# A two-layer transformer on one Trainium2 core: router logits from the residual, kept tokens by tile, quartered refills for two products

## The chip, the core and the metric

The kernel runs as one program on one core of a Trainium2 chip. The metric is the device time of an execution in microseconds; lower is better. Five engines work side by side, each with its own instruction queue: TensorE (PE: products and transposes into PSUM banks), VectorE (DVE), ScalarE (ACT), GpSimd (POOL), and SyncE (SP), which here only issues DMA transfers. They meet by semaphores. A queue is in order: an instruction that waits holds all that are behind it.

## The reference

All data are float32, S = 256 tokens, D = 1024 features, two layers. A layer is a mixer (layer 0: latent attention, MLA; layer 1: sparse attention, NSA) and a mixture of 16 experts, each followed by a layer norm of `alpha * x + y`.

```python
x = layer_norm(DN_ALPHA * x + mixer(x), ln1_g[i], ln1_b[i])
y = hier_moe(x, ...)
x = layer_norm(DN_ALPHA * x + y, ln2_g[i], ln2_b[i])

def hier_moe(xt, wg, bg, we, be, w1, w3, w2):
    pg = softmax(xt @ wg + bg)                # 4 groups, the best one is taken
    le = (xt @ we[best group]) + be           # its 4 experts, the best two are taken
    gate = one_hot(expert_id) * (top_v * pg_top)
    for e in range(16):
        y = y + gate[:, e:e+1] * ((silu(xt @ w1[e]) * (xt @ w3[e])) @ w2[e])
```

## The kernel before

Tokens are held in two tiles of 128 rows (`x_tok[:, t, :]`, t = 0, 1), and transposed as `xT`. Both lie in one SBUF tensor, `tokens`: columns 0 to D are tile 0, D to 2D tile 1, the rest is xT.

**Weights.** The matrices of the experts (w1, w3, w2, of 2 MiB, 2.1 MB, each) stream from HBM through a ring of ten slots, 48 of them a layer. SyncE issues a refill as soon as the product that last used the slot is done (`free(name)`, which waits on the PSUM bank that this product filled). Nine slots are weight memory or work memory; slot 9 (`TOKENS_SLOT`) is the `tokens` tensor itself, which the experts no longer need once every token has been gathered, so its first refill waits for the readers of x and xT. Slot 8 lies where the gain and the shift of the norm stand, and is free when tile 1 is normed. The two slots that pair 0's w1 leaves are refilled in quarters (`parted`, `part_of_tile`), each as the product has used its rows; the ones that its w3 leaves are refilled whole. The list order of the issues is written out in `experts(l)` of the SyncE program.

**Experts in pairs.** The tokens of an expert, up to 64, are gathered to the columns of `xe`. A pair of experts runs as products of 64 stationary columns each into the halves of a bank: h1 (w1), h3 (w3), transposes of the hidden rows, then w2 in two halves, whose rows the scatter product of the next pair adds into the banks `moe_y`. These banks are begun by `alpha_x`, a product of alpha times the identity with x. All products of the pairs are on line 938.

**Routing.** Ahead of the pairs, for each tile: the rows are normed (DVE), transposed (PE, L816), copied to xT (ACT or DVE), multiplied with the router weights (`routed_tile_logitsT`, L855; `tile_logits`, L863); DVE picks group and experts (`route`), PE counts places (`list_positions`, L871 and L873; `expert_positions`, L879 to L882), DVE makes a selection matrix (`picks`), and PE gathers with it (L891). `keep_clock` products (L807) compute nothing; they fill a gap in TensorE's work. The order on PE is written out in `rest_of_projection` (routing of tile 0, between the products of the output projection, L838) and `experts`; the order on DVE in `mixed`.

**Kept tokens.** If an expert has more than 64 tokens, the rest is computed after the pairs by `rest_of_tokens`, which needs xT again. So xT is saved to HBM (`xT_kept`) by a DMA of ACT's queue before slot 9 is refilled, and SyncE waits for it:

```python
filled(sp, f"gather{l}03")
sp.wait_ge(xT_saved, 16 * (l + 1))
for cols in (slice(0, D), slice(NT * D, SLOT)):
    sp.dma_start(slot_view(s)[:, :, cols], src[:, :, cols]).then_inc(slot_loaded[s], 16)
filled(sp, f"gather{l}13")
```

The reload happens only if the count of such tokens is over zero; in the profiled execution it doesn't run.

## Time and profile before

| | |
|---|---|
| median of 3 runs | 741.98 us (741.78 to 743.35) |
| the profiled execution, its own time | 741.65 us |
| its span | 739.8 us |
| TensorE busy | 712.0 us, 96% |
| HBM traffic | 240.38 MB, mean 325 GB/s |
| layer 0: last projection product, first expert product, end of the pairs | 115, 133.4, 339 us |
| layer 1: the same | 503, 521.5, 727 us |

Busy times overlap between engines; a busy TensorE is not one at its peak. "L938" is line 938 of the kernel before. A row of waits names who waited, then `<-` and whose work ended the wait. DMA transfers run on 16 engines that all queues share. A float32 product is recorded as two matmul records.

### The profile page before, as it was taken

How to read it: one execution, taken by the hardware profiler on the slowest of the kernel's cores; microseconds unless marked ns; L12 is line 12 of the kernel's file. 1: busy time of each engine (PE TensorE's matmuls, PEld its weight loads, DVE VectorE, ACT ScalarE, POOL GpSimd, SP SyncE). 2: the span in 40 equal slices, each digit the busy share in tenths (PEclk: the TensorE clock that was granted, in tenths of full speed). 3: DMA queues.
4: the chain of work that ended last, by engine and by line, in shares of the span. 5: the costliest groups of instructions: out<-in, count | busy, mean ns of one | idle time of the engine just before them, and what ended most of it. 6: DMA issues, size and time to landing. Idle time of an engine off the chain costs nothing.

```text
span 739.8 us, 9045 instructions
## 1 busy us (share of the span) xinstructions
PE 712.0 (96%) x3418; PEld 368.7 (50%) x3418; DVE 218.4 (30%) x765; ACT 143.7 (19%) x387; POOL 20.4 (3%) x38
## 2 busy tenths in 40 slices
PE   9999999999999998999999999999999999998995
PEld 8875546433333332335888866646433333332331
DVE  0256546312101210205001388536312101210205
ACT  0106602211101110100101278602211101110100
POOL 1210000000000000001100000000000000000000
PEclk9999999999999999999999999999999999999998
DMA  8993147999999999998985330147999999999992
GB/s 328 411 423 139 36 192 274 351 431 425 430 426 427 429 429 427 425 379 314 384 315 201 114 115 2 23 205 287 351 431 427 428 429 425 427 430 429 426 375 77
DMA packets 33003, 240.38 MB, mean 325 GB/s; under 512 B 2640, under 2 KB 4992, under 8 KB 21056
## 3 DMA queue, kind: packets, MB, share of 16 engines
q1 hardware_dynamic: 31296, 232.86, 77.3%
q0 software_dynamic: 1376, 4.84, 1.7%
q10 hardware_dynamic: 288, 2.10, 0.7%
q8 instruction: 29, 0.48, 0.3%
q14 instruction: 14, 0.11, 0.0%
HBM read 236.64 MB, written 3.15 MB: 324 GB/s over the span
## 4 chain that ended last, share of the span: by engine, by line
PE 82%; DMA 10%; DVE 6%; issue 1%; ACT 0%; SPq 0%; DVEq 0%
PE bank L938 38%; DMA tokens<-in_moe_w 9%; PE bank L1221 7%; PE bank L838 7%; PE bank L957 6%; PE bank L1071 3%; PE bank L1051 2%; PE bank L891 2%; PE bank L1360 1%; PE bank L1239 1%; PE bank L1297 1%; PE bank L986 1%; PE bank L1124 1%; PE bank L1305 1%; DVE work L2012 1%; PE bank L1173 1%
## 5 line engine op out<-in xcount | busy, mean ns | idle before, releaser
L938 PE MATMUL bank<-weight_slots,work 128*64 128x512 f32 x960 | 210.4, 594 | 1.9 <-DVE work L1832 1.1
L938 PEld LDWEIGHTS bank<-weight_slots,work 128*64 128x64 f32 x960 | 68.5, 137 | 138.8 <-issue 137.2
L938 PE MATMUL bank<-work 128*64 128x512 f32 x448 | 130.1, 601 | 6.5 <-DMA tokens<-in_moe_w 5.4
L1386 ACT ACTIVATE work<-bank 128x256 f32<-128x256 f32 (+5 forms) x104 | 48.7, 494 | 248.6 <-PE bank L991 152.5
L938 PEld LDWEIGHTS bank<-work 128*64 128x64 f32 x448 | 40.4, 139 | 91.3 <-issue 89.7
L1825 DVE TENSOR_TENSOR work<-work,bank 128x512 f32<-128x512 f32 x16 | 11.0, 688 | 217.5 <-PE bank L938 217.5
L938 PE MATMUL bank<-tokens,work 128*64 128x512 f32 x128 | 59.5, 620 | 0.0
L838 PE MATMUL bank<-weight_slots,work 128*128 128x512 f32 x128 | 59.4, 603 | 0.0
L1221 PE MATMUL bank<-tokens,weight_slots 128*128 128x256 f32 x256 | 55.7, 379 | 0.0
L957 PE MATMUL bank<-work 128*128 128x512 f32 x112 | 53.8, 606 | 0.0
L1221 PEld LDWEIGHTS bank<-tokens,weight_slots 128*128 128x128 f32 x256 | 48.6, 190 | 6.8 <-issue 0.2
L1461 ACT ACTIVATE work<-bank 128x512 f32<-128x512 f32 x16 | 9.6, 597 | 137.0 <-PE bank L938 137.0
L1840 DVE COPY work<-bank 128x512 f32<-128x512 f32 x16 | 11.1, 692 | 82.5 <-PE bank L938 82.5
L838 PEld LDWEIGHTS bank<-weight_slots,work 128*128 128x128 f32 x128 | 22.8, 190 | 23.9 <-issue 23.6
L957 PEld LDWEIGHTS bank<-work 128*128 128x128 f32 x112 | 19.2, 190 | 25.7 <-issue 25.7
L1573 ACT ACTIVATE work<-work,nsa_small 128x256 f32<-128x256 f32 (+1 forms) x64 | 28.1, 447 | 4.1 <-DVE nsa_small L2012 4.1
L1071 PE MATMUL bank<-work,weight_slots 128*128 128x256 f32 x104 | 23.4, 381 | 0.0
L1386 ACT ACTIVATE work<-work 128x512 f32 (+2 forms) x30 | 19.1, 635 | 21.4 <-issue 19.0
L1071 PEld LDWEIGHTS bank<-work,weight_slots 128*128 128x128 f32 x104 | 19.6, 190 | 3.8 <-issue 1.4
L761 POOL TENSOR_TENSOR small<-small 128x1 f32<-128x1 f32 (+1 forms) x9 | 7.1, 794 | 511.0 <-DVE small L1613 507.3
L2012 DVE CUSTOM_DVE_ANT_0 work<-bank,work 128x256 f32<-128x256 f32 (+1 forms) x64 | 18.4, 353 | 2.3 <-PE bank L1297 2.3
L1051 PE MATMUL bank<-tokens,weight_slots 128*128 128x256 f32 x80 | 18.2, 385 | 0.3 <-DMA weight_slots<-in_mla_w_in 0.2
(205 smaller groups left out, 630.4 us busy)
## 6 DMA issues: line engine op xcount, KB each, us to landing
weight_slots<-in_moe_w SPq DMA_DIRECT2D x52, 2048.0 KB, 21.8
work<-in_moe_w SPq DMA_DIRECT2D x28, 2048.0 KB, 23.8
tokens<-in_moe_w SPq DMA_DIRECT2D x6, 2048.0 KB, 29.0
weight_slots<-in_moe_w SPq DMA_DIRECT2D x16, 512.0 KB, 11.1
weight_slots<-in_moe_w SPq DMA_DIRECT2D x8, 1024.0 KB, 33.0
weight_slots<-in_nsa_w_in SPq DMA_DIRECT2D x4, 2048.0 KB, 18.8
weight_slots<-in_mla_w_o SPq DMA_DIRECT2D x2, 2048.0 KB, 32.8
weight_slots<-in_nsa_w_o SPq DMA_DIRECT2D x2, 2048.0 KB, 15.2
```

Of the source, the lines that this page charges most:

```text
L838: ins = pe.matmul(bk(nm)[:, :], oT[:, k, t * P:(t + 1) * P], w[:, k % 4, half * NB:(half + 1) * NB], start=(k == 0), stop=(k == KD - 1))
L891: ins = pe.matmul(bk(nm)[:, (k % 2) * S:(k % 2 + 1) * S], x_tok[:, t, k::KD], pick[:, t, :], start=True, stop=True)
L938: ins = pe.matmul(out[CAP * x:CAP * (x + 1), :], src(x, k), ws[x][:, k, cols], start=(k == 0), stop=(k == chunks - 1))
L957: ins = pe.matmul(bk(nm)[:, :], scatT_f[p % 2][:, t * P:(t + 1) * P], ye[:, half * NB:(half + 1) * NB], start=False, stop=False, skip_grou ...
L1051: ins = pe.matmul(bk(f"latT{c}")[:, 0:S], cols, xT[:, k, :], start=(k == 0), stop=(k == KD - 1))
L1071: ins = pe.matmul(bk(nm)[:, u * S:(u + 1) * S], w[:, c0 + u * P:c0 + (u + 1) * P], latT3[:, first + c, :], start=(c == 0), stop=(c == len( ...
L1221: ins = pe.matmul(out, w[:, k, c0:c0 + P], xT[:, k, :], start=(k == 0), stop=(k == KD - 1))
L1386: return act.activation(out, in_, ACT.Copy)
L1573: act.activation(s[:, c0:c1], s[:, c0:c1], ACT.Exp, bias=v4d["nm"][:, h, t, b:b + 1], scale=-1.0, accum_out=v4d["z"][:, h, t, b:b + 1]).th ...
L1825: drain(dve.tensor_tensor(hid, silu, bk(h3)[:, :], ALU.mult), h3)
L1840: drain(copy(ye[:, NB:2 * NB], bk(y1)[:, :]), y1)
L2012: ins = dve.tensor_tensor_reduce(n_s[h % NSA_SCORE_BUFS][:, c0:c0 + w], bk(nm)[:, p0:p0 + w], dist[:, t * P:t * P + w], float(slopes[h]), ...
```

## The change

The router logits are taken from the residual instead of the normed rows. With `h = (r - mean) * rstd * gain + shift` and router weights W, `h @ W + b` is `rstd * (r @ (gain * W)) - rstd * mean * sum(gain * W) + sum(shift * W) + b`. DVE scales the router weights by the gain once (`router_sides`; gain and shift come feature by feature in a new input, `norm_fm`), PE makes the two column sums (`router_sums`), and PE transposes the rows of the residual before DVE norms them in place, now in two steps (`centred`, `scaled`) with the routing between.

- Projection and routing are reordered on PE: tile 0's place products stand before the last projection products, tile 1's transposes behind one gather quarter; eight `keep_clock` products in one place become three and three in two; the two `alpha_x` products of tile 1 move from before the gathers of tile 1 to behind the h3 product of pair 0.
- On DVE the loads of register values (`kept`, `at0`) stand before the residual of tile 1's second half, `places` before it too, and the second half of tile 1 is scaled after its routing.
- Instead of xT, x is kept (`x_kept`), each tile by a DMA of POOL's queue once it is normed; `rest_of_tokens` loads x and transposes it.
- SyncE refills slot 9 in three pieces: the xT columns after the logits product of tile 1, the first D columns after the alpha products of tile 0, the columns D to 2D after all quarters and after the alpha products of tile 1.
- The slots left by pair 0's w3 are refilled in quarters too.

```diff
-ROUTE_FILL = 8
+LOGIT_FILL = 3
+LIST_FILL = 3
-FIRST_PRODUCTS = tuple(f"h1.{l}.0" for l in range(DEPTH))
+FIRST_PRODUCTS = [tuple(f"{h}.{l}.0" for h in ("h1", "h3")) for l in range(DEPTH)]
...
-                    if (p, w, what, x) == parted[0]:
-                        for h in range(PARTS):
-                            if h < PARTS - 1:
-                                sp.wait_ge(first_rows_used, (PARTS - 1) * l + h + 1)
-                            else:
-                                filled(sp, f"h1.{l}.0")
-                            for t in parted:
-                                part_of_tile(t, h)
+                    if (p, w, what, x) == parted[0][0]:
+                        for i, group in enumerate(parted):
+                            for h in range(PARTS):
+                                if h < PARTS - 1:
+                                    sp.wait_ge(first_rows_used[i], (PARTS - 1) * l + h + 1)
+                                else:
+                                    filled(sp, FIRST_PRODUCTS[l][i])
+                                for t in group:
+                                    part_of_tile(t, h)
+                        sp.wait_ge(x_saved[1], 16 * (l + 1))
+                        sp.wait_ge(tokens_weighed, l + 1)
+                        cols = slice(D, NT * D)
+                        sp.dma_start(slot_view(TOKENS_SLOT)[:, :, cols], src[:, :, cols]).then_inc(slot_loaded[TOKENS_SLOT], 16)
...
-                        filled(sp, f"gather{l}03")
-                        sp.wait_ge(xT_saved, 16 * (l + 1))
-                        for cols in (slice(0, D), slice(NT * D, SLOT)):
-                            sp.dma_start(slot_view(s)[:, :, cols], src[:, :, cols]).then_inc(slot_loaded[s], 16)
-                        filled(sp, f"gather{l}13")
-                        cols = slice(D, NT * D)
+                        filled(sp, f"logitsT{l}1")
+                        cols = slice(NT * D, SLOT)
+                        sp.dma_start(slot_view(s)[:, :, cols], src[:, :, cols]).then_inc(slot_loaded[s], 16)
+                        sp.wait_ge(x_saved[0], 16 * (l + 1))
+                        filled(sp, f"gather{l}03")
+                        sp.wait_ge(first_weighed, l + 1)
+                        cols = slice(0, D)
                         sp.dma_start(slot_view(s)[:, :, cols], src[:, :, cols]).then_inc(slot_loaded[s], 16)
...
+                pool.dma_start(norm_fm, a["norm_fm"][l]).then_inc(router_loaded, 16)
...
+            def roots_and_tokens(l):
+
+                for t in range(NT):
+                    inverse_root(1 + NT * 2 * l + t, rstd[:, t:t + 1], var_eps[:, t:t + 1])
+                    normed(pool, 2 * l, t)
+                    cols = slice(t * D, (t + 1) * D)
+                    pool.dma_start(x_kept[:, cols], x_t[:, cols]).then_inc(x_saved[t], 16)
...
-                project(kind, 1, 0, range(KD))
-                tile_transposes(xname, 2 * l, 0)
+                pe.wait_ge(router_summed, l + 1)
+                may_fill(pe, f"router_sums{l}")
+                fill(pe.matmul(bk(f"router_sums{l}")[:, 0:2 * NRP], ones[:, :], column_sums, start=True, stop=True), f"router_sums{l}")
+                project(kind, 1, 0, (0, 1))
+                for q in (0, 1):
+                    drained(pe, f"{kind}_y{q}")
+                tile_transposes(xname, 0)
+                project(kind, 1, 0, (2, 3))
+                routed_tile_logitsT(l, xname, 0)
+                project(kind, 1, 0, (4,))
+                tile_logits(l, 0)
+                project(kind, 1, 0, (5, 6, 7))
                 project(kind, 1, 1, (0, 1))
-                pe.wait_ge(router_loaded, 32 * (l + 1))
-                routed_tile_logitsT(l, xname, 0)
-                project(kind, 1, 1, (2,))
-                tile_logits(l, 0)
-                project(kind, 1, 1, (3, 4, 5))
-                pe.wait_ge(ones_set, 1)
                 list_positions(l, 0)
-                project(kind, 1, 1, (6, 7))
+                expert_positions(l, 0)
+                project(kind, 1, 1, range(2, KD))
 
             def experts(l, xname):
-                expert_positions(l, 0)
-                gather(l, 0, (0, 1))
-                alpha_x(l, 0)
-                tile_transposes(xname, 2 * l, 1)
-                gather(l, 0, (2,))
+                gather(l, 0, (0,))
+                for q in (2, 3):
+                    drained(pe, f"{('mla', 'nsa')[l]}_y{q}")
+                tile_transposes(xname, 1)
+                gather(l, 0, (1,))
                 routed_tile_logitsT(l, xname, 1)
-                gather(l, 0, (3,))
+                keep_clock(LOGIT_FILL, 5)
                 tile_logits(l, 1)
-                alpha_x(l, 1, (0,))
-                keep_clock(ROUTE_FILL, 0)
+                gather(l, 0, (2, 3))
+                alpha_x(l, 0, (0,))
+                keep_clock(LIST_FILL, 0)
                 list_positions(l, 1)
                 expert_positions(l, 1)
-                alpha_x(l, 1, (1,))
+                alpha_x(l, 0, (1,))
                 gather(l, 1)
...
                     elif not p:
+                        alpha_x(l, 1)
                         pe.wait_ge(over_ready, l + 1)
...
+            def router_sides(l):
+
+                dve.wait_ge(router_loaded, 48 * (l + 1))
+                wide = [P, KD, NRP]
+                st(dve.tensor_tensor(shifted_w, rw, bc(shift_fm.unsqueeze(2), wide), ALU.mult))
+                st.wait()
+                st(dve.tensor_tensor(rw, rw, bc(gain_fm.unsqueeze(2), wide), ALU.mult))
+                st(dve.tensor_reduce(column_sums[:, NRP:], shifted_w.rearrange("p k c -> p c k"), AX, ALU.add))
+                st.wait()
+                dve.tensor_reduce(column_sums[:, 0:NRP], rw.rearrange("p k c -> p c k"), AX, ALU.add).then_inc(router_summed, 1)
...
+                router_sides(l)
                 for half in range(2):
                     residual(name, 0, half)
-                layer_norm(2 * l, 0)
+                variance(2 * l, 0)
+                side_terms(l)
+                centre_residual(xname, 0)
+                logit_terms(l, 0)
+                for c in range(2):
+                    scaled(0, c)
+                route(l, 0)
                 residual(name, 1, 0)
-                route(l, 0)
                 picks(l, 0)
-                residual(name, 1, 1)
-                layer_norm(2 * l, 1)
                 places(l, 0)
-                xT_copy(xname, 3)
                 drained(dve, f"place{l}0")
                 kept = [dve.value_load(starts[0:1, 2 * NE + x:2 * NE + x + 1], min_val=0, max_val=CAP) for x in range(2)]
                 at0 = dve.value_load(starts[0:1, 1:2], min_val=0, max_val=P)
+                residual(name, 1, 1)
+                variance(2 * l, 1)
+                centre_residual(xname, 1)
+                logit_terms(l, 1)
+                scaled(1, 0)
                 route(l, 1)
+                scaled(1, 1)
                 picks(l, 1)
                 places(l, 1)
```

## Rows read from the trace of the kernel before

**Rows 1.** The page: TensorE busy; memory traffic in 40 slices of 18.5 us.
```profile
PE 712.0 (96%) x3418; PEld 368.7 (50%) x3418; DVE 218.4 (30%) x765; ACT 143.7 (19%) x387; POOL 20.4 (3%) x38
...
GB/s 328 411 423 139 36 192 274 351 431 425 430 426 427 429 429 427 425 379 314 384 315 201 114 115 2 23 205 287 351 431 427 428 429 425 427 430 429 426 375 77
```

**Rows 2.** Who waited for whom, TensorE: us in total, times, longest.
```profile
PE bank L938 <- DMA tokens<-in_moe_w: 5.4, 2, 2.7
PE bank L986 <- DVE work L1825: 2.8, 4, 0.9
...
PE bank L816 <- DVE tokens L1630: 1.2, 2, 0.6
```

**Rows 3.** The chain that ended last: start us, us, what.
```profile
88.70 16.51 PE bank L838 x38
...
250.09 7.04 PE bank L938 x32
257.52 34.90 DMA tokens<-in_moe_w
292.56 8.46 PE bank L938 x32
```

**Rows 4.** Stretches: engines' busy us (instructions), granted clock, DMA share, GB/s.
```profile
116.50:134.30 17.80, 16.90 (x95) 12.87 (x96) 10.37 (x42) 5.77 (x13) 0.98 (x1) 1.00 0.96 391
134.30:138.00 3.70, 3.70 (x20) 1.28 (x18) 3.02 (x19) 0.31 (x2) 0.00 (x0) 1.00 0.48 137
138.00:147.40 9.40, 9.40 (x46) 3.01 (x42) 1.14 (x5) 1.88 (x2) 0.00 (x0) 1.00 1.01 388
147.40:290.00 142.60, 140.78 (x622) 50.44 (x622) 23.17 (x56) 16.62 (x30) 0.00 (x0) 1.00 1.01 428
292.00:294.00 2.00, 1.45 (x4) 0.60 (x6) 0.00 (x0) 0.00 (x0) 0.00 (x0) 0.50 1.04 442
522.50:526.00 3.50, 3.50 (x20) 1.22 (x18) 2.85 (x18) 0.31 (x2) 0.00 (x0) 1.00 0.45 116
```

**Rows 5.** SyncE's issues, first mixture: start us, us, queue, line, out<-in.
```profile
115.09 0.80 SPq L630 DMA_DIRECT2D weight_slots<-in_moe_w  x2
119.82 0.33 SPq L630 DMA_DIRECT2D work<-in_moe_w  x1
135.64 0.80 SPq L681 DMA_DIRECT2D tokens<-in_moe_w  x2
```

**Rows 6.** Who waited for whom, SyncE's queue, whole execution.
```profile
SPq L679 <- DMA xT_kept<-tokens: 30.6, 2, 15.4
```

**Rows 7.** Timeline of TensorE: start us, us, line, what, count, [idle before].
```profile
114.90 0.29 PE L879 MATMUL bank<-small,const 128*128 128x16 f32 x2
...
117.35 1.88 PE L824 MATMUL bank<-tokens,const 128*128 128x512 f32 x4
...
124.82 1.95 PE L807 MATMUL bank<-ones 128*128 128x128 f32 x16
127.06 0.36 PE L871 MATMUL bank<-small,const 128*128 128x16 f32 x2 [0.29 <-DVE small L1695]
...
133.38 13.95 PE L938 MATMUL bank<-weight_slots,work 128*64 128x512 f32 x64
...
149.73 2.80 PE L938 MATMUL bank<-work 128*64 128x512 f32 x12 [0.57 <-DVE work L1832]
```

**Rows 8.** Timeline of DVE (VectorE), the same columns.
```profile
115.10 0.69 DVE L1651 SCALAR_TENSOR_TENSOR tokens<-tokens,bank 128x512 f32<-128x512 f32 x1 [0.30 <-PE bank L838]
...
116.87 1.41 DVE L1618 SCALAR_TENSOR_TENSOR tokens<-tokens,small,work 128x512 f32<-128x512 f32 x2
...
124.08 0.18 DVE L1670 TENSOR_TENSOR small<-bank,small 128x24 f32<-128x24 f32 x1 [2.35 <-PE bank L863]
...
126.67 0.24 DVE L1695 SCALAR_TENSOR_TENSOR small<-const,small 128x16 f32<-128x16 f32 x1
```

**Rows 9.** DMA issues by line: count, KB each, median us to landing.
```profile
tokens<-in_x POOLq DMA_DIRECT2D x1, 1024.0 KB, 9.9
```

133 lines of the change are left out of this document (87 added, 46 removed).

## The prediction, as it went on record

> **What bounds the kernel now.** I read the page first, then who waited for whom, then the chain, then the bytes per stretch, and only then the instructions between the projection and the first expert product. TensorE is busy for 712 of 739.8 us [rows 1], so at first sight only TensorE work counts. But the slices show memory traffic at some 428 GB/s all through both mixtures [rows 1], and the longest wait of TensorE is not on an engine: L938 waits twice, 2.7 us each, for a weight tile in `tokens` [rows 2]. The reader should then look at the chain: it leaves TensorE at 257.5, runs through a transfer of 34.9 us and comes back at 292.56 [rows 3], and L938's second wait is the like of it in the second mixture. A transfer that is issued 35 us before it lands stands behind about 15 MB, or seven tiles of 2.1 MB, so the slot had been free for long and it is the stream of weights that is late. Its rate agrees: 428 GB/s without a break from 147.4 to 290 [rows 4]. A pair of experts takes TensorE some 25 us (48 products of 0.43 us and the scatters and transposes between them) and six tiles, 12.6 MB, which is 29.4 us of stream, so each pair eats up lead that was built before the mixture, and the lead is gone in pair 6. After the wait the product pair takes 8.46 us instead of 7.04 [rows 3], with a granted clock of 0.50 of full speed, the 1.2 GHz level, in the two microseconds behind TensorE's idle stretch [rows 4].
>
> So each mixture has two limits close to each other. TensorE's own work would end it 2.7 + 1.4 = 4.1 us earlier. The stream allows almost nothing of that: the four tiles behind the late one, 8.4 MB at 428 GB/s, take 19.6 us and are in at about 312.1, and TensorE starts on the last two of them at about 312.4 (8.46 us of products, then some 4.3 of scatters and transposes, then 7.04), so some 0.3 us of play is left. **What the change does to the time is mainly what it does to the stream of weights between 115 us and the late tile; TensorE's gain is spent in the same wait.**
>
> **Where the stream loses time before.** Up to 115 us it has nothing to fetch, as its first refills wait for the last projection product [rows 5]; that stays. From 116.5 to 134.3 it moves three tiles and the 1 MB copy `xT_kept` at 391 GB/s. Then it runs dry: 137 GB/s from 134.3 to 138, that is 3.7 x (1 - 137/428) = 2.5 us lost, and 3.5 x (1 - 116/428) = 2.6 us in the second mixture [rows 4]. The reason stands in SyncE's queue: it waits 30.6 us, half of it in each mixture, for the copy of xT to land before it may refill slot 9 at 135.64 [rows 5, 6], and the quarters of the slots of pair 0's w1 are queued behind that, although the first quarter was free at 133.38 + 1.75 = 135.1 [rows 7]. From 138 to 147.4, when mostly quarters move, the rate is 388 GB/s with the DMA engines fully busy: 9.4 x (1 - 388/428) = 0.9 us lost for 3.65 MB.
>
> **The change, part by part.**
>
> Projection. One product of 64 columns (`router_sums`) and the place products of tile 0 (0.4 us before, behind the projection [rows 7]) now stand ahead of the last projection product; against that the first `list` product no longer waits 0.4 us for DVE. The second list shows the like of that wait, 0.29 us: the member starts at 126.67, the product at 127.06 [rows 8, 7]. DVE takes the residual of tile 0's second half when its product is done, at about 98.3 in both orders (22 of the 38 records of 0.43 us from 88.70 on [rows 3]); now PE transposes the residual at about 100.2, four records later, instead of the normed rows at 105.2, DVE centres it in place (1.4 us), forms the terms (four small operations of about 0.2 us), scales (1.4), is through at about 104.5 and has the logits at about 104.7. Members follow 2.6 + 0.2 us after the logits are taken up [rows 8], at about 107.5, while PE reaches the list product at about 108.9. So the last projection product ends at 115.1 as before, within 0.2 us, and so do the first refills. DVE's four operations on the router weights (some 0.4 us each at 256 columns, an estimate from the 0.69 us of 512 [rows 8]) lie in its wait for the projection; if that cover were gone they would cost 1.6 us. The third small load in `load_router` is issued by POOL in a stretch where POOL waits for DVE; without that cover it would be one issue, under 1 us.
>
> Between projection and first product, 115.1 to 133.38. Out of TensorE's path go the place products of tile 0 (0.4), two of eight fillers (0.5 of 1.95), the wait for the normed tile 1 (0.6), the wait for the member (0.3) [rows 2, 7] and two alpha products (1.7 of the row's 1.88 [rows 7]): 3.5 us, first product at about 129.9. The two alpha products go between h3 and the overflow product of pair 0. There they cover the wait for DVE L1825, 2.8 us in four places [rows 2], but DVE's reduction and the transposes now come after them: 1.7 + 0.15 + 0.55 + 0.8 = 3.2 us from the end of h3 to w2 instead of the 2.4 from 147.3 to 149.73 [rows 7]. TensorE's net gain is 3.5 - 0.8 = 2.7 us a mixture. The register loads of DVE move into its wait for the last projection product, 115.1 against 111.4 when DVE is through with tile 0's places; if they took all of these 3.7 us and more, the residual of tile 1 would start late by the rest, and with it everything in (d) below.
>
> Stream. (a) Half of the kept copy (0.52 MB, tile 0) leaves at about 105, when the stream is idle, and lands by 115 if it takes the 9.9 us of the POOL load of x [rows 9]; only tile 1's half is moved in the busy stretch. That saves 0.52 MB / 428 GB/s = 1.2 us. (b) The xT part and the first D columns of slot 9 are free when their readers are done, about 118.7 and 125.2, no copy to wait for. SyncE now has three tiles (6.3 MB), 1.6 MB of slot 9 and 0.5 MB of the copy, 8.4 MB or 19.6 us from 116.7 on, so until 136.3, and the first quarter of w1 is free at 129.9 + 1.75 = 131.6. The gap closes: 2.5 us. (c) The w3 slots of pair 0 are refilled in quarters too. They aren't needed early, the stream is backed up by then; what they bring is rows of 4 KB: 4.2 MB at the rate of the quarters cost 0.9 x 4.2 / 3.65 = 1.0 us more. (d) Slot 8's refill is behind the norm of tile 1, whose second half is now scaled after the routing. From the residual at 115.1: 1.4 with the statistics and 0.4 for the variance, transposes done at 117.0, centring 1.4, terms 0.5, scale 0.7, routing 2.8, scale 0.7 [rows 8], sum about 123.3 instead of 119.8 [rows 5]. The two tiles ahead of it last until 126.5; with 1.6 us from issue to flow that leaves 1.6 us of cover. Behind this waiting instruction stand slot 9 and all quarters.
> Sum per mixture: 2.5 + 1.2 - 1.0 = 2.7 us earlier at the late tile, two mixtures 5.4 us.
>
> The Trainium skill speaks against (c): DMA: Bandwidth & Descriptors, "Measured" under Bandwidth and "Anatomy of one DMA", want transfers of 1 MiB or more and give a fixed 2.0 us a DMA beside bytes/436. Eight quarters take the place of two transfers; were that cost paid in line, six more DMAs would take 12 us a mixture, and the change would lose. The same page's specifications call 512 bytes enough for line rate; by that the quarters would cost nothing and the sum be 3.7 us a mixture. The trace lies near the second: quarters of 512 KB ran at 388 GB/s against 428 [rows 4]. Read as a price of a transfer and not of its rows, that is 0.9 us for some eight of them, 0.7 us for six more and 3.0 us for the sum, which is inside the forecast.
>
> What TensorE makes of it: it gains 2.7 us too, so its wait at the late tile stays at 2.7 us and the slow clock behind it stays. Slot 9 could wait earlier now: its last columns are issued only after the second alpha product (about 145.5), behind 8.4 MB of quarters, and land at about 160 to 161.5; h3 of pair 1 wants them at about 160.8. A wait of up to 1 us there would be taken from the later one.
>
> **The rivals.**
> A. The quarters cost nothing and the stretch from 116.5 also runs faster, since half the copy is gone (it lost 17.8 x (1 - 391/428) = 1.5 us; half of that back): 2.5 + 1.2 + 0.8 + 0.3 of play = 4.8 a mixture, 732.1 us. For it: DMA engines at 1.01 busy say little about bytes. Against: the quarters' rate in both mixtures.
> B. The gap closes only in part or opens in another place: the quarters cost double (2.0) and slot 8's refill comes 2.6 us late, so 1.0 us more idle: 2.5 + 1.2 - 2.0 - 1.0 = 0.7 a mixture, 740.2 us. It has the long DVE order for it, with 1.6 us of cover.
> C. Slower: the decision chain of tile 1 holds SyncE's queue. If the second scaled half comes later than 123.3 + 1.6 + 2.7 = 127.6, every further microsecond idles the stream with all behind it; 6 us late would give 741.65 + 2 x 1.7 = 745 us. Needed is a wait of over 4.3 us in a chain of which I count each step; only the transposes and the logits' product come from another engine.
> D. The stream isn't the limit, and the wait for the late tile goes with TensorE's gain passed on in full: 2 x (2.7 + 4.1) = 13.6 us, 728.1 us. Against it stand the 34.9 us from issue to landing [rows 3].
>
> **How the numbers follow.** The sum is made against the profiled execution, 741.65 us (span 739.8); the median of the runs is 741.98. 741.65 - 5.4 = 736.2 us. Chances: forecast (734 to 738.5) 0.58, A 0.15, B 0.15, C 0.06, D 0.02, and 0.04 for a stream gain that is eaten to nothing, 740.2 to 743. The bounds of A and B, 732.1 and 740.2, make the range and leave out some 0.2. Faster by over 0.2% (1.5 us, about what can be told from no change here) holds for the forecast, A, D and most of B: 0.87; within 0.2%: 0.06; slower: 0.07.
>
> **What would show it.** DMA rate without a gap between 117 and 147 and like it in the second mixture; the first expert product at about 129.9; the late tile still in `tokens`, with a wait of 2 to 3.5 us split perhaps with h3 of pair 1; the end of each mixture 2.7 us earlier, not 6.8. Wrong would be a dip at about 127 (B, C), a rate of 428 in the quarters (A), or no wait for a tile at all (D).

## The result: 734.6 us, 1.2% less time, and the profile after

| | before | changed |
|---|---|---|
| median of 4 runs | 742.66 us (741.78 to 743.70) | 734.60 us (732.62 to 734.98) |
| ratio to before, 95% interval | | 0.9883 [0.9864, 0.9902] |
| the profiled execution, its own time | 741.65 us | 734.98 us |
| its span | 739.8 us | 733.2 us |

The change saves 8.1 us by the medians. The forecast was 736.2 us, 5.4 us less than before; the range of 732.1 to 740.2 holds the result.

The profiled execution of the changed kernel is one of the longer ones of its kind, and part of what it differs from before has nothing to do with the change. So I measure each mixture by itself, from TensorE's first record of the last stretch of the projection to its first instruction behind the last scatter (first mixture), and to its last scatter (second). TensorE's timeline of the kernel before at the two ends of the first mixture (start us, us, engine, line, what, count):

```profile
88.63 6.71 PE L838 MATMUL bank<-weight_slots,work 128*128 128x512 f32 x15
...
342.83 3.06 PE L807 MATMUL bank<-ones 128*128 128x128 f32 x26
```

The same view of the changed kernel, both ends with the places between them that the prediction spoke of:

```profile
91.16 9.71 PE L868 MATMUL bank<-weight_slots,work 128*128 128x512 f32 x22
...
131.92 13.95 PE L975 MATMUL bank<-weight_slots,work 128*64 128x512 f32 x64
...
149.26 7.09 PE L975 MATMUL bank<-work 128*64 128x512 f32 x32 [0.57 <-DVE work L1925]
...
290.83 0.61 PE L975 MATMUL bank<-work 128*64 128x512 f32 x1 [1.90 <-DMA tokens<-in_moe_w]
...
310.53 4.94 PE L975 MATMUL bank<-weight_slots,work 128*64 128x512 f32 x22 [1.27 <-DMA weight_slots<-in_moe_w]
...
341.22 3.06 PE L836 MATMUL bank<-ones 128*128 128x128 f32 x26
```

The first mixture takes 342.83 - 88.63 = 254.2 us before and 341.22 - 91.16 = 250.1 us after. The second takes 727.32 - 477.68 = 249.6 and 720.67 - 474.90 = 245.8 us: 4.1 + 3.9 = 8.0 us, which is the difference of the medians. The rest of the profiled execution is 2.5 us longer ahead of the first mixture (91.16 against 88.63) and 1.2 us shorter in the attention stage between the mixtures (341.22 to 474.90 is 133.7 us, 342.83 to 477.68 is 134.9), in code that the diff leaves alone. TensorE's granted clock accounts for most of both. Each kernel has one spell of 3.4 us at half the clock where the other has none, which costs 1.7 us. A stretch of the changed kernel and one of the kernel before (busy us of each engine with instructions, granted clock, DMA share, GB/s):

```profile
32.00:34.00 2.00, 2.00 (x6) 1.64 (x5) 0.00 (x0) 0.00 (x0) 0.00 (x0) 0.50 1.00 399
```

```profile
422.00:424.00 2.00, 2.00 (x6) 1.55 (x6) 1.27 (x3) 0.63 (x1) 0.00 (x0) 0.50 0.90 385
```

Each lies within a spell at 1.2 GHz; a second profiled execution of the changed kernel has no such stretch ahead of the first mixture, and starts its projection stretch at 88.72 us.

The page of the changed kernel gives TensorE 706.7 us of busy time, 96%. Its traffic in 40 slices, which answers to [rows 1]:

```profile
GB/s 319 415 381 198 1 259 213 406 417 428 427 426 429 427 429 426 426 390 306 386 328 198 132 128 3 7 253 252 411 420 426 427 429 426 427 429 427 427 380 76
```

Who waited for whom, TensorE (us in total, times, longest), which answers to [rows 2]:

```profile
PE bank L975 <- DMA tokens<-in_moe_w: 4.1, 2, 2.2
PE bank L975 <- DMA weight_slots<-in_moe_w: 2.4, 2, 1.3
```

The wait for a tile in `tokens` is shorter, 1.9 and 2.2 us instead of 2.7 each, and a second wait stands behind it, 1.3 and 1.1 us for a tile in `weight_slots`. The wait for DVE's reduction (L1825 before, L1918 now) comes twice instead of four times, 1.7 us in all instead of 2.8: in pair 0 of each mixture the alpha products cover it. The wait of the transposes for the normed tile 1 is no longer among the rows.

Parts of the chain that ended last, which answers to [rows 3]:

```profile
271.53 38.87 DMA weight_slots<-in_moe_w
310.53 7.09 PE bank L975 x32
```

The chain still goes through a transfer that is issued 38.9 us before it lands (39.5 in the second mixture), so it is still the stream that is late, but the products behind it take 7.09 us and no longer 8.46. At 163.35 the chain names slot 9's refill, issued at 148.23 and landed after 15.0 us, as the releaser of pair 1's h3; the timeline shows no idle time there of over 0.1 us. In the second profile of this kernel TensorE waits 0.4 us at the same place.

SyncE's issues in the first mixture, which answer to [rows 5]:

```profile
117.63 0.80 SPq L643 DMA_DIRECT2D weight_slots<-in_moe_w  x2
125.95 0.33 SPq L643 DMA_DIRECT2D work<-in_moe_w  x1
126.33 0.43 SPq L699 DMA_DIRECT2D tokens<-in_moe_w  x1
...
133.90 14.22 SPq L669 DMA_DIRECT2D weight_slots<-in_moe_w  x16
148.23 1.03 SPq L686 DMA_DIRECT2D tokens<-in_moe_w  x1
```

The copy is no longer among the waits of the queue (15.4 us a mixture [rows 6]); its halves are issued by POOL and land after 7.3 us, as the row of DMA issues says:

```profile
x_kept<-tokens POOLq DMA_DIRECT2D x4, 512.0 KB, 7.3
```

Now the stretches of the first mixture. Times of the two kernels are compared by what has passed since SyncE issued the first refills (115.09 before, 117.63 after). Before, the stretches that [rows 4] do not have:

```profile
116.50:125.47 8.97, 8.36 (x51) 6.10 (x51) 5.26 (x19) 3.90 (x7) 0.98 (x1) 1.00 0.92 378
125.47:134.30 8.83, 8.54 (x46) 6.77 (x46) 5.11 (x24) 1.87 (x6) 0.00 (x0) 1.00 0.99 404
...
147.40:155.10 7.70, 6.61 (x34) 2.81 (x36) 3.38 (x10) 2.24 (x4) 0.00 (x0) 1.00 1.04 430
```

And after:

```profile
119.03:128.00 8.97, 8.95 (x62) 7.22 (x61) 7.74 (x33) 4.17 (x8) 1.13 (x2) 1.00 0.93 393
128.00:136.83 8.83, 8.83 (x40) 5.46 (x42) 5.38 (x26) 2.18 (x8) 0.00 (x0) 1.00 0.99 399
136.83:140.53 3.70, 3.70 (x20) 1.16 (x18) 0.98 (x4) 1.40 (x2) 0.00 (x0) 1.00 1.00 414
140.53:149.93 9.40, 8.83 (x42) 3.62 (x40) 1.72 (x4) 0.87 (x2) 0.00 (x0) 1.00 1.03 413
149.93:157.63 7.70, 7.70 (x38) 2.60 (x36) 2.44 (x7) 1.86 (x3) 0.00 (x0) 1.00 1.02 408
165.00:290.00 125.00, 123.93 (x544) 44.30 (x540) 19.09 (x45) 14.25 (x25) 0.00 (x0) 1.00 1.01 428
290.00:294.00 4.00, 3.17 (x16) 1.40 (x18) 0.00 (x0) 0.00 (x0) 0.00 (x0) 1.00 1.00 426
```

| us since the first refills | before, GB/s | after, GB/s | more weights after, MB | worth at 428 GB/s |
|---|---|---|---|---|
| 1.4 to 19.2 | 378, 404 (1.05 MB of it the copy) | 393, 399 (0.52 MB of it the copy) | 0.62 | 1.4 us |
| 19.2 to 22.9 | 137 | 414 | 1.02 | 2.4 us |
| 22.9 to 32.3 | 388 | 413 | 0.24 | 0.5 us |
| 32.3 to 40 | 430 | 408 | -0.17 | -0.4 us |

That is 1.7 MB or 4.0 us, with each copy counted whole in the first row. The late tile in `tokens` ends TensorE's wait 292.56 - 115.09 = 177.5 us after the first refills before and 290.83 - 117.63 = 173.2 us after: 4.3 us earlier. What the queue of the refills had moved by then, counted from the first refills, is nearly the same amount in both kernels (queue: packets, MB, share of the 16 engines), first before, then after:

```profile
q1 hardware_dynamic: 6103, 72.21, 97.6%
```

```profile
q1 hardware_dynamic: 6961, 72.11, 99.4%
```

The 0.10 MB between them are the 0.2 to 0.3 us that the four stretches leave over.

### The profile page after: what moved, and what is told of

Its sections match the earlier page's. It is cut to its first block, busy times and chain, and to the rows that moved or that the text cites. A ratio compares the mean times of both kernels' runs of the same rounds, so it can differ in the third digit from the quotient of the medians.

```text
span 733.2 us, 9071 instructions
## 1 busy us (share of the span) xinstructions
PE 706.7 (96%) x3414; PEld 368.0 (50%) x3414; DVE 222.9 (30%) x783; ACT 144.1 (20%) x389; POOL 22.1 (3%) x44
## 4 chain that ended last, share of the span: by engine, by line
PE 80%; DMA 14%; DVE 4%; SPq 1%; issue 1%; ACT 0%; DVEq 0%
PE bank L975 36%; DMA weight_slots<-in_moe_w 11%; PE bank L868 8%; PE bank L1267 8%; PE bank L994 5%; PE bank L1116 3%; PE bank L922 2%; DMA tokens<-in_moe_w 2%; PE bank L1096 2%; PE bank L1407 1%; DVE work L2105 1%; PE bank L1285 1%; DMA weight_slots<-in_mla_w_in 1%; PE bank L1169 1%; PE bank L1344 1%; PE bank L1218 1%
## 5 line engine op out<-in xcount | busy, mean ns | idle before, releaser
L975 PE MATMUL bank<-work 128*64 128x512 f32 x448 | 127.1, 594 | 5.4 <-DMA tokens<-in_moe_w 4.1
L975 PEld LDWEIGHTS bank<-work 128*64 128x64 f32 x448 | 39.5, 137 | 87.6 <-issue 86.0
L1918 DVE TENSOR_TENSOR work<-work,bank 128x512 f32<-128x512 f32 x16 | 11.0, 688 | 215.5 <-PE bank L975 215.5
L975 PE MATMUL bank<-tokens,work 128*64 128x512 f32 x128 | 56.5, 595 | 0.0
L994 PEld LDWEIGHTS bank<-work 128*128 128x128 f32 x112 | 19.2, 190 | 25.7 <-issue 25.7
L1116 PE MATMUL bank<-work,weight_slots 128*128 128x256 f32 x104 | 25.0, 399 | 0.0
L782 POOL TENSOR_TENSOR small<-small 128x1 f32<-128x1 f32 (+1 forms) x9 | 5.5, 610 | 481.5 <-DVE small L1661 478.4
L1433 ACT ACTIVATE tokens<-bank 128x512 f32<-128x512 f32 x11 | 6.0, 595 | 66.8 <-PE bank L844 66.8
```

What stands on the lines that cost most here:

```text
L975: ins = pe.matmul(out[CAP * x:CAP * (x + 1), :], src(x, k), ws[x][:, k, cols], start=(k == 0), stop=(k == chunks - 1))
L994: ins = pe.matmul(bk(nm)[:, :], scatT_f[p % 2][:, t * P:(t + 1) * P], ye[:, half * NB:(half + 1) * NB], start=False, stop=False, skip_grou ...
L1116: ins = pe.matmul(bk(nm)[:, u * S:(u + 1) * S], w[:, c0 + u * P:c0 + (u + 1) * P], latT3[:, first + c, :], start=(c == 0), stop=(c == len( ...
L1433: return act.activation(out, in_, ACT.Copy)
L1918: drain(dve.tensor_tensor(hid, silu, bk(h3)[:, :], ALU.mult), h3)
```

## The experiments

The theory was: the length of a mixture is set by the stream of weights, and the gain is work that the stream could do earlier (the gap closed, half the copy out of the way), while the quarters cost less than was forecast. The rivals: TensorE's own shorter way to the first product brought the gain; or the quarters themselves brought it; or the slow clock, which is missing behind the late tile. Each kernel below was timed in turns with the kernel before on the same chip; its median stands beside the ratio. The lengths of the two mixtures are taken as above from each profile:

| kernel | median us | ratio [95%] | first mixture | second |
|---|---|---|---|---|
| before | 742.3 to 742.7 | 1 | 254.2 | 249.6 |
| changed, first runs | 734.60 | 0.9883 [0.9864, 0.9902] | 250.1 | 245.8 |
| changed, again | 733.24 | 0.9881 [0.9857, 0.9906] | 250.2 | 245.5 |
| `fill12` | 734.19 | 0.989 [0.9868, 0.9913] | 249.9 | 245.5 |
| `fill24` | 737.62 | 0.9936 [0.9915, 0.9958] | 251.6 | 247.2 |
| `w3_whole` | 733.28 | 0.9881 [0.9855, 0.9907] | 250.2 | 245.2 |
| `late_first` | 735.01 | 0.9902 [0.9884, 0.9921] | 250.3 | 246.1 |
| `hold` | 743.76 | 1.002 [1.0005, 1.0034] | 254.0 | 249.2 |
| `no_store1` | 732.40 | 0.9858 [0.9841, 0.9875] | 248.8 | 244.3 |
| `before_no_copy` | 739.67 | 0.9958 [0.9944, 0.9972] | 253.0 | 248.0 |
| `before_no_copy_w3_quarters` | 738.22 | 0.9939 [0.9918, 0.9959] | 252.1 | 246.1 |
| `early_halves` | 730.41 | 0.9836 [0.9822, 0.9851] | 248.5 | 243.6 |
| `early_halves_2` | 729.40 | 0.9823 [0.9803, 0.9842] | 247.5 | 242.8 |

**The changed kernel again**, without an edit, on the chip of the next three kernels.

> The changed kernel itself, beside the others on the same chip, as the measure for them. Both theories: 0.988 to 0.990 of the kernel before.

It gave 733.24 us, and mixtures of the same length as the first profile to 0.3 us, though its stages around them differ. So the lengths of the mixtures can be compared to some 0.3 us, whole executions only to a microsecond or more.

**More work for TensorE.** Filler products are put behind the scatter of pair 1, a place where TensorE's queue has nothing else to wait for; 12 take 2.7 us, 24 take 5.4 us.

```diff
                     if p and not last:
                         scatter(p - 1, 0)
+                        if p == 1:
+                            keep_clock(12, 2)
```

> The changed kernel with 12 products that compute nothing (24 records, some 2.8 us) behind the first scatter product of pair 1 in each mixture. Stream theory: TensorE waits 1.9 and 1.3 us for late tiles in the first mixture of the changed kernel and 2.2 and 1.1 in the second, so up to 3.2 us of such work is free: within 0.6 us of the changed kernel, and the two waits together fall from 3.2 to about 0.4 us. TensorE theory (the gain of the change is the shorter path from the projection to the first product): 5.6 us slower.

> As the run with 12 such products, but 24 (some 5.5 us a mixture). Stream theory: 2 x (5.5 - 3.2) = 4.6 us slower than the changed kernel and no wait for a tile is left. TensorE theory: 11 us slower.

With 12, the mixtures keep their length (249.9 and 245.5), so 2.7 us of TensorE's work a mixture are free. TensorE's waits show where it went; of the waits for weights of the experts only this row is left:

```profile
PE bank L975 <- DMA weight_slots<-in_moe_w: 1.4, 2, 0.8
```

With 24, no wait for an expert tile is left at all, and the mixtures grow by 1.5 and 1.7 us (against the changed kernel of the same chip). So of 5.4 us 3.7 to 3.9 were free. That is TensorE's distance from its own limit, a little more than the 1.9 + 1.3 us of waits that its rows show. A theory by which TensorE's work sets the time needs some +5 us for the first of these kernels and +11 for the second; they gave +1.0 and +4.4. It falls.

**The w3 slots refilled whole**, all else as changed.

```diff
-FIRST_PRODUCTS = [tuple(f"{h}.{l}.0" for h in ("h1", "h3")) for l in range(DEPTH)]
+FIRST_PRODUCTS = [(f"h1.{l}.0",) for l in range(DEPTH)]
```

> The changed kernel with the slots of pair 0's w3 refilled whole again. If quarters cost what the prediction took (1.0 us a mixture), it is 2.0 us faster than the changed kernel. If they cost next to nothing, as the 410 to 414 GB/s of that stretch in the changed kernel say (0.3 us), it is within 0.8 us of it. If the early quarters are what closes the gap, it is slower and the trace shows the stream running dry near 148.

The time is that of the changed kernel: 733.28 against 733.24 us, with 250.2 and 245.2 us for the mixtures. Its stretch from 32.3 to 40 us after the first refills:

```profile
148.14:155.84 7.70, 7.70 (x38) 2.60 (x36) 2.44 (x7) 1.86 (x3) 0.00 (x0) 1.00 1.03 422
```

The two stretches ahead of it run at 412 GB/s each, against 414 and 413 with quarters. Only this last one differs, 422 against 408, by 7.7 x (422 - 408) = 0.11 MB or 0.25 us. The late tile in `tokens` ends TensorE's wait 173.1 and 172.7 us after the first refills, against 173.2 and 173.4 with quarters, so the quarters may cost the stream 0.1 to 0.7 us a mixture; in the time, six transfers more or less a mixture don't show. This refutes the size of the term that charged 1.0 us for these quarters, and also the rival by which they alone brought the gain.

It also answers the slow clock. In the first mixture TensorE waits 2.2 us for the late tile, and a stretch behind it runs at half the clock:

```profile
289.50:292.50 3.00, 3.00 (x10) 1.20 (x8) 0.00 (x0) 0.00 (x0) 0.00 (x0) 0.50 1.00 426
```

The mixture is as long as without it (250.2 us against 250.1 and 250.2): what TensorE loses there it does not wait at the tile after the next. So the missing slow clock didn't bring the gain.

**The first product late.** Sixteen more filler products ahead of the gather of tile 1 delay the whole first pair.

```diff
                 alpha_x(l, 0, (1,))
+                keep_clock(16, 0)
                 gather(l, 1)
```

> The changed kernel with 16 products that compute nothing (some 3.6 us) ahead of the gathers of tile 1, so that the first expert product starts as late after the last projection product as before the change. Stream theory: the first quarter comes free just as the work ahead of it in the stream runs out, and some 3.9 us a mixture of TensorE's time were free in the run with 24 such products; within 1 us of the changed kernel in all. TensorE theory: 7.2 us slower, all but 1 us of the gain gone.

TensorE's first product now starts at 135.08 us, 17.6 us after the first refills instead of 14.3, almost as late as before the change (18.3), and the first quarters go out at 137.06, 19.6 us after the first refills at 117.48 instead of 16.3, as SyncE's issues show:

```profile
137.06 12.82 SPq L669 DMA_DIRECT2D weight_slots<-in_moe_w  x16
```

Against the two profiles of the changed kernel the mixtures are 0.1 to 0.2 and 0.3 to 0.6 us longer. So TensorE's 3 us are worth nearly nothing in this kernel: what it loses here it loses out of its waits (0.6 and 0.9 us are left for weights). Nor does the stream run dry, 19.2 to 22.9 and 22.9 to 32.3 us after the first refills:

```profile
136.68:140.38 3.70, 3.70 (x20) 1.25 (x18) 2.94 (x17) 0.28 (x2) 0.00 (x0) 1.00 1.00 410
140.38:149.78 9.40, 9.40 (x44) 3.12 (x41) 1.23 (x4) 1.88 (x2) 0.00 (x0) 1.00 1.01 406
```

What stands ahead of the quarters, 8.4 MB or 19.6 us at 428 GB/s, lasts until about 21.2 us after the first refills, and quarters that are issued at 19.6 are in time, with nothing to spare. TensorE's shorter way and the quarters of w3 were taken back one at a time; the changed kernel without both was not run, so that neither is needed holds only with the other in place.

**The wait for the copy put back**, for tile 1's half, ahead of slot 9's first piece. Nothing that TensorE does changes.

```diff
                         filled(sp, f"logitsT{l}1")
+                        sp.wait_ge(x_saved[1], 16 * (l + 1))
                         cols = slice(NT * D, SLOT)
```

> The changed kernel, but SyncE waits for the copy of tile 1 to land before it refills any part of slot 9, so slot 9 and the quarters queue up behind that landing as before the change. Stream theory: three tiles and the copy last until about 137 us on this kernel's clock; the stream runs dry for about 2 us in each mixture, and the time is about 4 us longer than that of the changed kernel, while TensorE's path to the first product is as short as in it. TensorE theory: no difference.

The whole gain is gone: 743.76 us, 1.002 [1.0005, 1.0034], with mixtures 3.9 and 3.4 us longer than changed. That is more than expected, which was some 2 us a mixture. (The profiled execution took 741.83 us, so the mixtures account for nearly all of its distance to the changed kernel; the median lies 1.9 us higher, and what the other executions have more is not shown.) SyncE's wait and its issue of slot 9's first piece, and the stretches in which the stream runs dry:

```profile
SPq L698 <- DMA x_kept<-tokens: 21.6, 2, 11.2
```

```profile
135.49 0.33 SPq L700 DMA_DIRECT2D tokens<-in_moe_w  x1
```

```profile
130.57:134.77 4.20, 4.20 (x22) 1.44 (x20) 3.38 (x20) 0.31 (x2) 0.00 (x0) 1.00 0.68 279
134.77:138.47 3.70, 3.70 (x20) 1.15 (x17) 0.98 (x4) 1.41 (x2) 0.00 (x0) 1.00 0.54 152
```

Against 428 GB/s they lose 4.2 x (1 - 279/428) + 3.7 x (1 - 152/428) = 1.5 + 2.4 = 3.9 us, the 3.9 us by which the mixture is longer. TensorE does its part as early as in the changed kernel and waits for `tokens` 9.6 us in all, in four places, instead of 4.1 in two. The longest wait, 4.4 us, is at h3 of pair 1, whose tile in slot 9 is now late; the tile that was late before comes 177.2 us after the first refills, 4.0 us later than in the changed kernel, and TensorE, held up already, waits 0.2 us for it. This is the strongest single result: one wait of a queue, and no instruction of an engine, takes the whole gain away.

**No copy of tile 1.** The kernel leaves out that half of the kept tokens, and the wait for it.

```diff
-                    pool.dma_start(x_kept[:, cols], x_t[:, cols]).then_inc(x_saved[t], 16)
+                    if t == 0:
+                        pool.dma_start(x_kept[:, cols], x_t[:, cols]).then_inc(x_saved[t], 16)
```

> The changed kernel without the copy of tile 1 to memory (that half of the kept tokens is left out; it is read only if an expert has more than 64 tokens). Stream theory: 0.52 MB less in the busy stretch, 1.2 us a mixture, 2.4 us faster, and each wait for a late tile 1.2 us shorter. TensorE theory: no difference.

Each mixture is 1.3 and 1.5 us shorter than with the copy, for 0.52 MB, or 1.2 us at 428 GB/s. So bytes of the copy in the busy stretch cost about what bytes of weights cost, and at that price the half that the change moved ahead of the stretch brought as much.

**The kernel before without its copy.** It leaves out the copy of xT and the wait for it, and has neither the router's earlier start nor the quarters of w3.

```diff
-                for q in range(4):
-                    drained(act, f"{xname}{q}")
-                act.dma_start(xT_kept, xT_t).then_inc(xT_saved, 16)
...
-                        sp.wait_ge(xT_saved, 16 * (l + 1))
+                        filled(sp, f"logitsT{l}1")
```

> The kernel before without its copy of xT (left out, as above) and without the wait for it; nothing else changed, TensorE's order is that of before. Stream theory: 1.05 MB less (2.5 us) and the dry stretch closed (2.5 us), so 4.9 us a mixture for the stream; TensorE's own limit allows 2.7 us of wait and 1.4 of slow clock: 8.2 us faster than before at most, and at least 7. TensorE theory: no difference to before.

This expectation missed. 3.1 us by the medians, 1.2 and 1.6 us a mixture, instead of the 7 to 8 us that the closed gap and the missing bytes come to. The issues (the first refills are at 117.14) and the stretches:

```profile
125.97 0.80 SPq L681 DMA_DIRECT2D tokens<-in_moe_w  x2
...
137.39 6.17 SPq L655 DMA_DIRECT2D weight_slots<-in_moe_w  x8
149.41 0.80 SPq L630 DMA_DIRECT2D weight_slots<-in_moe_w  x2
```

```profile
136.30:140.04 3.74, 3.74 (x20) 1.29 (x18) 3.05 (x19) 0.31 (x2) 0.00 (x0) 1.00 0.88 324
140.04:149.44 9.40, 9.40 (x46) 3.02 (x42) 1.13 (x5) 1.88 (x2) 0.00 (x0) 1.00 0.97 360
149.44:157.14 7.70, 6.61 (x34) 2.80 (x36) 3.38 (x10) 2.24 (x4) 0.00 (x0) 1.00 0.97 355
```

Slot 9 goes out 8.8 us after the first refills instead of 20.6, but no other slot comes free sooner than before: the first quarters wait for TensorE's product and go out 20.3 us after the first refills (137.39), and the w3 slots wait for the end of h3, 32.3 us after them (149.41). The stream is slow in three stretches behind one another, 19.2 to 40 us after the first refills. Against 428 GB/s it loses 3.7 x (1 - 324/428) = 0.9, 9.4 x (1 - 360/428) = 1.5 and 7.7 x (1 - 355/428) = 1.3 us, 3.7 in all. Before, the same stretches lost 2.5, 0.9 and nothing, 3.4 us. So the loss did not go, it was spread out.

One would say that the stream starves because slots come free too late. The trace doesn't bear that out. From 21 to 28 us after the first refills there were always quarters issued and not yet landed, and the DMA engines had packets under way for 89% of it; in `late_first` the same stretch has quarters that land after as long a time, and moves a third more. First this kernel, then `late_first`, over 7 us (queue: packets, MB, share; then the issues: KB each, median us to landing):

```profile
q1 hardware_dynamic: 579, 2.11, 89.0%
...
weight_slots<-in_moe_w SPq DMA_DIRECT2D x7, 512.0 KB, 7.5
```

```profile
q1 hardware_dynamic: 757, 2.78, 99.8%
...
weight_slots<-in_moe_w SPq DMA_DIRECT2D x8, 512.0 KB, 7.8
```

The third stretch is slow although 4.2 MB of refills are issued at its start. The same whole tiles ran at 430 GB/s there before the change, and in the second mixture of this kernel at 392.

A second loss stands behind it. When the late tile came, the queue had moved more than in any kernel above, where it was 72.1 to 72.2 MB:

```profile
q1 hardware_dynamic: 6133, 72.70, 99.2%
```

That is 0.5 MB too much, or 1.1 us, of tiles that stand behind the late one (0.36 MB in the second mixture). The trace has 16 landing events for each transfer, as many as there are DMA engines. For the whole tiles from 50 to 80 us after the first refills the first and the last of the 16 lie 3.7 us apart in this kernel (2.7 in the second mixture), 2.2 and 2.1 before, 1.7 and 1.8 in the changed kernel. So the engines are out of step here, and a tile waits for the last of them. With both losses the sum comes out: by 172 us after the first refills the weights are 1.16 and 0.94 MB ahead of before, 2.7 and 2.2 us; less 1.1 and 0.8 us that leaves 1.6 and 1.4 us, and the late tile came 1.6 and 1.3 us earlier. What put the engines out of step is not shown.

**The same with the w3 slots in quarters** tests whether their late release has a part in it.

```diff
-FIRST_PRODUCTS = tuple(f"h1.{l}.0" for l in range(DEPTH))
+FIRST_PRODUCTS = [tuple(f"{h}.{l}.0" for h in ("h1", "h3")) for l in range(DEPTH)]
```

> The kernel before without its copy, as in the earlier run, and with pair 0's w3 slots refilled in quarters. There the dry stretch had moved: 355 to 360 GB/s from 23 to 40 us behind the last projection product, where the stream waits for the whole of h3. Stream theory: the quarters open that stretch at above 400 GB/s, some 2 us a mixture, so 3.5 to 4.5 us faster than the run without the copy (0.990 of before). If quarters cost what the prediction took, or the stream isn't the limit: no faster than that run (0.996).

```profile
140.05:149.45 9.40, 9.40 (x46) 3.02 (x42) 1.14 (x5) 1.88 (x2) 0.00 (x0) 1.00 0.97 356
149.45:157.15 7.70, 6.61 (x34) 2.80 (x36) 3.39 (x10) 2.25 (x4) 0.00 (x0) 1.00 1.02 413
```

The last of the slow stretches is filled (355 to 413), the one ahead of it stays (360 and 356). The mixtures are 0.9 and 1.9 us shorter, less than the some 2 us a mixture that were expected. The first agrees with the stretch, 7.7 x (413 - 355)/428 = 1.0 us. In the second the weights are 0.47 MB or 1.1 us ahead of the run without quarters by 172 us, and the engines are nearer in step (2.3 us between the first and the last landing of a tile): the tile that ends the last wait comes with 80.56 MB moved instead of 80.89, another 0.8 us. The medians of the two kernels, 1.4 us apart, were taken against different runs of before, with ratios of 0.9958 and 0.9939 whose intervals overlap. So here the quarters of w3 are worth about 1 us a mixture, and in the changed kernel nothing. That they fill a stretch which whole tiles left slow is shown; that the slots came free too late is not, since the whole tiles were issued at its start.

**Work for the stream earlier still.** The halves of the two `w_o` slots that the first two quarters of the projection have used up can be refilled before its last product ends, and slot 9's xT part can go ahead of slot 8.

```diff
+                        if x == 0:
+                            filled(sp, ("mla_y2", "nsa_y2")[l])
+                            for y in range(2):
+                                half_rows(y, 0)
                         free(name)
+                        half_rows(x, 1)
```

> The changed kernel with two further refills ahead of their time: the slots that hold the output projection's weights get every other row of their first expert tiles as soon as the product of the first half of tile 1 is done (2.1 MB, 4.9 us of stream, into a stretch in which it is idle), and the xT part of slot 9 is filled ahead of slot 8. Stream theory: some 4 us earlier at the late tiles, so TensorE's waits of 3.2 us a mixture go and TensorE's own path is the limit: about 6 us faster than the changed kernel. TensorE theory: no difference.

The ratio is 0.9836 [0.9822, 0.9851], 3 us below the changed kernel where 6 had been expected. The stream starts sooner, and is then slow at another place, where slot 8 and slot 9 come free no earlier: 343, 361 and 317 GB/s in stretches of 3, 4 and 6 us from 10 us after the first refills on, against 367, 417 and 409 at the same places in the changed kernel.

The last kernel adds the part of slot 8 above the gain and shift, which nobody reads, to what is issued at once.

```diff
                     if s == normalized and s not in seen:
+                        filled(sp, ("mla_y3", "nsa_y3")[l])
+                        cols = slice(NT * D, SLOT)
+                        sp.dma_start(slot_view(s)[:, :, cols], at_expert(w, e0 + 2 * p + x)[:, :, cols]).then_inc(slot_loaded[s], 16)
                         filled(sp, f"logitsT{l}1")
```

> As the run with early halves, and slot 8, whose upper half holds the attention output and not the norm's gain and shift, gets that half (1 MB) as soon as the last projection product is done. The early halves had dry stretches of 349, 352 and 300 GB/s from 10 to 23 us behind that product, 2.8 us lost. Stream theory: 2 us of it come back, of which TensorE can use the 1.4 to 1.9 us it still waits: 2 to 4 us faster than early halves, 0.978 to 0.981 of before. Rival (the early halves cost TensorE or memory as much as they give): no faster than early halves, 0.984.

It gives 729.40 us, 0.9823 [0.9803, 0.9842], with mixtures another 1.0 and 0.8 us shorter. That is 1.0 us by the medians where 2 to 4 had been expected, and the intervals of the two kernels overlap. It is the fastest kernel of the study, 4 to 5 us below the changed one. Two of the three stretches are filled (395 and 418 GB/s), the last is still slow, with its DMA engines at 93%:

```profile
134.73:140.73 6.00, 6.00 (x32) 2.00 (x30) 2.83 (x14) 1.51 (x2) 0.00 (x0) 1.00 0.93 300
```

## Why the prediction was right, and where it was off

**The bound.** That each mixture is bound by the stream held in every run: TensorE can take 2.7 us more work a mixture for nothing, a wait of SyncE's queue alone takes the whole gain away, and each kernel that moves weights earlier is faster. The estimate of TensorE's distance from its own limit, 4.1 us before the change, fits: 3.7 to 3.9 us were free after it, where the forecast leaves it unchanged.

**The gap.** Forecast 2.5 us a mixture, measured 2.4: the rate between 19.2 and 22.9 us after the first refills went from 137 to 414 GB/s. `hold` shows it from the other side. What the prediction did not see is that a rate behind the gap can fall when the gap closes. `before_no_copy`, with the first product 4 us later and the w3 slots whole, gets 1.2 to 1.6 us where 3.5 to 4.1 were expected from the gap and the bytes of the copy. That the changed kernel kept its rate of 408 to 414 GB/s there is something that the prediction took for granted, and in this it had luck.

**The copy.** Forecast 1.2 us for half of it, 1.4 measured with the stretch before the gap as a whole; the other half, taken out, gave 1.3 and 1.5.

**The quarters of w3: the term that was mis-sized.** Term (c) put them at -1.0 us a mixture. They cost next to nothing: all in all the stretches from 22.9 to 40 us gained 0.5 - 0.4 = 0.1 us on before, and `w3_whole` takes as long as the changed kernel. The error lay in how the 388 GB/s were read. I took them for the price of 4 KB rows. But in that stretch of the kernel before the stream was starting again after its gap, and the same kind of quarters, twice as many, ran at 413 GB/s behind a full queue. The rate of a stretch that begins dry is not the price of its transfers. `before_no_copy` says the same: behind its 324 the quarters ran at 360, in `late_first`, with quarters nearly as late (19.6 us after the first refills against 20.3) but no slow stretch ahead of them, at 406. How the missing 40 GB/s before are made up, a slow restart or too few transfers in the queue, I could not separate; the rows' own price is at most what 413 lacks to 428.

Six more transfers a mixture changed the medians by 0.04 us (733.24 and 733.28). The Trainium skill's 2.0 us a DMA (DMA: Bandwidth & Descriptors, "Anatomy of one DMA"), read as a cost in line, would have made 12 us of them; the page gives the figure for transfers issued by GpSimd, and puts most of it down to the confirmation of the last byte, so that reading was a rival and not the page's claim; the line rate from 512 bytes on, of the same page's specifications, is what these runs agree with, within the few per cent between 413 and 428 GB/s.

With term (c) at nothing the forecast's own sum is 2.5 + 1.2 = 3.7 us a mixture, 734.25 us against the profiled execution before, or 0.99 as a ratio; 3.9 and 4.1 us were measured. Rival A, which said that the quarters cost nothing, was right on that and 0.8 us a mixture too far on the rest: it wanted 0.8 us from the stretch from 116.5 on, where 0.2 came, and the 0.3 us of play. By the medians the result, 734.6 us, is nearer to the forecast (1.6 us from it, 2.5 from A); by the lengths of the mixtures, where 8.0 us were gained, it is nearer to A (9.6 forecast there, 5.4 here).

**The late tile and the slow clock: a step that missed.** The forecast had the wait at 2.7 us, with the slow clock behind it. The clock stayed at 1.00 between 290 and 294 us, so the products took 7.09 us and not 8.46, but the 1.4 us turned into a new wait at the tile after the next (1.3 us at 310.53), as the stream's limit did not move by it. The sum of the waits and the slow clock, 4.1 us before, is 1.9 + 1.3 = 3.2 us after. In `w3_whole` the slow clock is there and the mixture no longer. Nothing was gained from the clock, and the forecast, which took nothing from it, lost nothing by the miss.

**Times on the way.** The last projection product ended 2.5 us later in the profiled execution, all of it from ahead of the mixture; from the first record of the projection stretch to the first refills it is 117.63 - 91.16 = 26.5 us, as before (115.09 - 88.63). TensorE's first product came 14.3 us after the first refills, 14.8 forecast; w2 of pair 0 at 31.6 us instead of 34.6, so TensorE gained 3.0 us, 2.7 forecast. Slot 8's refill was issued 125.95 - 117.63 = 8.3 us after them, 8.2 forecast, and its cover was enough. DVE's timeline of tile 1 in the changed kernel, which answers to [rows 8]:

```profile
117.64 0.69 DVE L1701 SCALAR_TENSOR_TENSOR tokens<-tokens,bank 128x512 f32<-128x512 f32 x1 [3.95 <-PE bank L868]
...
122.24 0.24 DVE L1718 SCALAR_TENSOR_TENSOR small<-bank,small,router_side 128x24 f32<-128x24 f32 x1
...
125.18 0.75 DVE L1670 SCALAR_TENSOR_TENSOR tokens<-tokens,small,work 128x512 f32<-128x512 f32 x1
```

The logits are taken up 4.6 us after the residual starts, and the second half is scaled 7.5 us after it, so rival C, with over 4.3 us of delay in this chain, had nothing to stand on. Its 3.95 us of idle time ahead of the residual hide the register loads. Slot 9's last columns went out at 148.23, 30.6 us after the first refills (30.4 forecast), and landed 15 us later; the wait of up to 1 us at h3 of pair 1 was within 0.1 us, and 0.4 us in the second profile.

**What stays open.** How the 388 GB/s behind the gap are made up; why `before_no_copy` is slow from 19.2 us after the first refills on, with refills in the queue, and what puts its DMA engines out of step; and whether the changed kernel can do without the earlier first product and the quarters of w3 at once.

## What to carry to other kernels

Where weights stream through a ring of slots, look for stretches in which the transfer engines are not full, and ask for each what could be issued there: a late issue behind another wait in the same queue costs all its idle time at the end. Closing one such stretch need not pay in full (1.2 to 1.6 us of an expected 3.5 to 4.1 in one kernel here), so follow the bytes moved up to the tile that is late, and not only the gap. Do not take the price of a transfer's shape from a stretch that starts after the queue has run dry, and do not take busy DMA engines for moved bytes.

## What the runs showed of the hardware

- A stretch of refills in 512 KB quarters with a full queue ran at 408 to 414 GB/s, whole tiles at 426 to 430; a stretch of quarters behind a dry one ran at 388, and two behind stretches of 324 and 345 at 360 and 356.
- At a busy share of 0.89 to 0.97 the 16 DMA engines moved 301 to 360 GB/s in `before_no_copy`, with refills in the queue; at 0.99 to 1.03 they moved 388 to 428 elsewhere. Its tiles had 16 landings spread over 3.7 us, 1.7 in the changed kernel, and its late tile came with 72.70 MB moved instead of 72.11.
- TensorE's idle time of 1.9 us ahead of 290.83 was followed by a granted clock of 1.00, that of 2.7 us before the change by 0.50 [rows 4]. Its length alone does not tell: 2.25 us in the second mixture of the changed kernel were followed by 1.00, 2.20 us in `w3_whole` by 0.50. Stretches at 0.50 also stand where TensorE was busy throughout (32 to 34 us in one kernel, 422 to 424 in the other), in code that both share, and come and go between executions.
- A copy of 512 KB that POOL issues landed in 7.3 us (median) where the load of 1 MB of [rows 9] took 9.9; moved in the busy stretch, its bytes cost the stream about their share at full rate, 1.3 to 1.5 us for 0.52 MB.
